# The decode samples' values of a hybrid decoder step in plain fp32, ahead of each group's keys

### Which function is being tuned?

```python
def branch_inputs(x, norm_w, w_in, q_norm_w, k_norm_w):
    xn = rms_norm(x, norm_w)
    z = xn @ w_in
    ...
    v = z[..., o:o + D_ATT].reshape(*lead, N_GROUPS, HEADS_PER_GROUP, HEAD_DIM); o += D_ATT
    ...
    k = rms_norm(k, k_norm_w)
# in reference(), for the 8 decode samples (4 new tokens each; one sample on each core):
        q, k, v, u, ga, gb = branch_inputs(xs, norm_mix_w[l], w_in[l], q_norm_w[l], k_norm_w[l])
        for g, (win, dil) in enumerate(zip(WINDOWS, DILATIONS)):
            new_kv = jnp.stack([k[:, :, g], v[:, :, g]], axis=2)
            ext = jnp.concatenate([caches[g][l].astype(new_kv.dtype), new_kv], axis=1)
            o, lse = window_attn_sample(q[:, :, g], ext[:, :, 0], ext[:, :, 1], win, dil)
```

### What does the change do?

The sample's value unit at the end of each group is replaced by two units. "vs" stands ahead of the group's keys: eight plain fp32 matmuls with the sample's activations (padded to 32 columns) as the stationary operand and the raw, unsplit chunks as the moving one, in four groups of 32 output partitions. "vsum" stands behind the first key unit: one matmul that adds the four parts, from a copy that ScalarE made of the bank. VectorE makes the padded operand and the summing matrix early, its splits of the value chunks wait for "vs", and the tables that place splits, norms and taps by unit are renumbered, some taps earlier.

```diff
 for _i in range(6):
     UNITS.append(("q", _i, [Q0 + _i]))
 for _g in range(NG):
+    UNITS.append(("vs", _g, [KV0[_g] + 2, KV0[_g] + 3]))
     for _x in range(2):
         for _p in range(len(KPIECES[_g])):
             UNITS.append(("k", (_g, _x, _p), [KV0[_g] + _x]))
-    for _b in V_ORDER[_g] + [len(VBLOCKS[_g])]:
+            if (_x, _p) == (0, 0):
+                UNITS.append(("vsum", _g, []))
+    for _b in V_ORDER[_g]:
         UNITS.append(("v", (_g, _b), [KV0[_g] + 2, KV0[_g] + 3]))
     if _g == 0:
         UNITS += [("gb", _j, [GB0 + _j]) for _j in range(KT)]
...
-BY_ACT = ("v", "gb", "ga")
+BY_ACT = ("v", "vs", "vsum", "gb", "ga")
...
-SPLIT_AT = {U_Q + 3: [0], U_Q + 5: [1], U_K0: [2], U_K0 + 1: [3], U_GB + 3: [4], U_GB + 4: [5], U_GB + 7: [6], U_K1 + 2: [7],
-            U_V1 + 3: [8], U_K2: [9], U_K2 + 1: [10], U_K2 + 3: [11]}
-X_SQUARE = {6: 1, 13: 2, U_V0 + 2: 3, U_K1: 4}
-X_FOLD = {7: 1, U_Q + 1: 2, U_GB: 3, U_K1 + 1: 4}
-X_MEAN = {9: 1, U_Q + 3: 2, U_GB + 2: 3, U_K1 + 2: 4}
-X_RSQRT = {10: 1, U_Q + 4: 2, U_GB + 3: 3, U_K1 + 3: 4}
-X_NORM = {9: (0, 0), 10: (0, 1), 13: (1, 0), 14: (1, 1), U_Q + 4: (2, 0), U_Q + 5: (2, 1), U_GB + 4: (3, 0), U_GB + 5: (3, 1),
+SPLIT_AT = {U_Q + 3: [0], U_Q + 5: [1], U_K0: [2], U_K0 + 2: [3], U_GB + 3: [4], U_GB + 4: [5], U_K1: [6], U_K1 + 3: [7],
+            U_V1 + 3: [8], U_K2: [9], U_K2 + 2: [10], U_K2 + 4: [11]}
+X_SQUARE = {6: 1, 13: 2, U_GB: 3, U_K1: 4}
+X_FOLD = {7: 1, U_Q + 1: 2, U_GB + 1: 3, U_K1 + 2: 4}
+X_MEAN = {9: 1, U_Q + 3: 2, U_GB + 3: 3, U_K1 + 3: 4}
+X_RSQRT = {10: 1, U_Q + 4: 2, U_GB + 4: 3, U_K1 + 4: 4}
+X_NORM = {9: (0, 0), 10: (0, 1), 13: (1, 0), 14: (1, 1), U_Q + 4: (2, 0), U_Q + 5: (2, 1), U_GB + 5: (3, 0), U_GB + 6: (3, 1),
           U_V1: (4, 0), U_V1 + 1: (4, 1)}
-X_HI = {11: 0, 15: 1, U_K0 + 1: 2, U_GB + 6: 3, U_V1 + 2: 4}
-X_LO = {12: 0, U_Q: 1, U_K0 + 1: 2, U_GB + 6: 3, U_V1 + 2: 4}
+X_HI = {11: 0, 15: 1, U_K0 + 2: 2, U_GB + 7: 3, U_V1 + 2: 4}
+X_LO = {12: 0, U_Q: 1, U_K0 + 2: 2, U_GB + 7: 3, U_V1 + 2: 4}
 
 TAP_ORDER = [(k, tau) for half in range(2) for tau in range(CW) for k in range(4 * half, 4 * half + 4)]
 
 
 def taps_in(s):
 
-    for to, n in ((KT, 0), (12, 2), (U_Q, 1), (U_K0, 1), (U_V0, 2), (U_GB, 5), (U_K1, 1), (U_V1, 7), (U_K2, 7), (U_V2, 10)):
+    for to, n in ((KT, 0), (12, 2), (U_Q, 1), (U_K0, 1), (U_V0, 2), (U_GB, 6), (U_K1 - 1, 2), (U_V1, 6), (U_K2 - 1, 8), (U_V2, 9)):
         if s < to:
             return n
     return 9
...
+    xsp = perm("xsp", [P, KT, 32])
+    vsq = perm("vsq", [P, GW])
...
+        G.memset(xsp[:, :, :], 0.0).then_inc(s_xsp0, 1)
...
         def values(u):
             kind, (g, b), chunks = UNITS[u]
             kv = [KV_CHUNKS.index(c) for c in chunks]
-            m = P if b < len(VBLOCKS[g]) else DS
-            if m == DS:
-                th, tl = xhi[:, :, :, MS - 1], xlo[:, :, :, MS - 1]
-            elif VBLOCKS[g][b] == "own":
+            if VBLOCKS[g][b] == "own":
                 pe.wait_ge(s_xo, 1)
                 th, tl = xoh, xol
             elif VBLOCKS[g][b] == "before":
...
             else:
                 r, m0 = VBLOCKS[g][b]
                 th, tl = xhi[:, :, r, m0:m0 + P], xlo[:, :, r, m0:m0 + P]
-            out = ps[0:m, u % NBANK, 0:GW]
+            out = bank(u)
             for k in range(KT):
                 c, f = k // 4, slice(k % 4 * GW, (k % 4 + 1) * GW)
                 hi, lo = whi[kv[c] % NW][:, f], wlo[chunks[c] % NRAW][:, f]
...
                 T.matmul(out, th[:, k], lo, start=False, stop=False)
                 mm = T.matmul(out, tl[:, k], hi, start=False, stop=k == KT - 1)
             mm.then_inc(s_unit, 1)
+
+        def sample_values(u):
+
+            kind, g, chunks = UNITS[u]
+            pe.wait_ge(s_xsp, 1)
+            for k in range(KT):
+                if k % 4 == 0:
+                    landed(pe, chunks[k // 4])
+                c = k % 4
+                mm = T.matmul(ps[32 * c:32 * c + 32, u % NBANK, 0:GW], xsp[:, k, :], raw[chunks[k // 4] % NRAW][:, c * GW:(c + 1) * GW],
+                              start=k < 4, stop=k >= 4, skip_group_check=True)
+            mm.then_inc(s_unit, 1)
+
+        def sum_values(u):
+            pe.wait_ge(s_quarters, 1)
+            freed(pe, AT_UNIT["vs", UNITS[u][1]])
+            T.matmul(ps[0:DS, u % NBANK, 0:GW], quarters[:, 0:DS], vsq[:, :], start=True, stop=True).then_inc(s_unit, 1)
 
         def keys(u):
             kind, (g, x, p), chunks = UNITS[u]
...
             elif kind == "v":
                 act.wait_ge(s_unit, u + 1)
                 g, b = i
-                if b < len(VBLOCKS[g]):
-                    A.copy(vblock(VB0[g] + b), bank(u)).then_inc(s_fa, 1)
-                else:
-                    A.copy(vs[:, g, :], ps[0:DS, u % NBANK, 0:GW]).then_inc(s_fa, 1)
+                A.copy(vblock(VB0[g] + b), bank(u)).then_inc(s_fa, 1)
+            elif kind == "vs":
+                act.wait_ge(s_unit, u + 1)
+                A.copy(vsq[:, :], bank(u)).then_inc(s_fa, 1)
+            elif kind == "vsum":
+                act.wait_ge(s_unit, u + 1)
+                A.copy(vs[:, i, :], ps[0:DS, u % NBANK, 0:GW]).then_inc(s_fa, 1)
...
         def split_lo(i):
             n = KV_CHUNKS[i]
             dve.wait_ge(s_hi, i + 1)
+            if i % 4 >= 2:
+
+                dve.wait_ge(s_unit, AT_UNIT["vs", i // 4] + 1)
             V.tensor_tensor(wlo[n % NRAW][:, :], raw[n % NRAW][:, :], whi[i % NW][:, :].bitcast(F32), ALU.subtract).then_inc(s_lo, 1)
 
...
             last.then_inc(s_xn, 1)
+            if (i, half) == (0, 1):
+                dve.wait_ge(s_xsp0, 1)
+                dve.drain()
+                V.tensor_copy(xsp[:, :, 0:DS], xn[:, :, OWN:OS]).then_inc(s_xsp, 1)
 
...
+            if s == U_Q:
+                dve.wait_ge(s_qkw, 48)
+                one = ident[:, :]
+                V.tensor_reduce(quarters[:, :], bass.AP(one.tensor, one.offset, [one.ap[0], [1, DS * NH], [32, 4]]), AX_X, ALU.add).then_inc(s_quarters, 1)
+            if s == U_GB + 2:
...
                 sample_max()
-                one = ident[:, :]
-                V.tensor_reduce(quarters[:, :], bass.AP(one.tensor, one.offset, [one.ap[0], [1, DS * NH], [32, 4]]), AX_X, ALU.add).then_inc(s_quarters, 1)
```

More of the change, by code:

```diff
@@ L275, in build @@
         sem(n) for n in ("s_S", "s_max", "s_P", "s_PT", "s_pta", "s_ptd", "s_O", "s_Pn", "s_ox"))
-    s_SS, s_smax, s_sP, s_sPn, s_sPT, s_spt, s_sO, s_osb, s_pst0, s_quarters = (
-        sem(n) for n in ("s_SS", "s_smax", "s_sP", "s_sPn", "s_sPT", "s_spt", "s_sO", "s_osb", "s_pst0", "s_quarters"))
+    s_SS, s_smax, s_sP, s_sPn, s_sPT, s_spt, s_sO, s_osb, s_pst0, s_quarters, s_xsp0, s_xsp = (
+        sem(n) for n in ("s_SS", "s_smax", "s_sP", "s_sPn", "s_sPT", "s_spt", "s_sO", "s_osb", "s_pst0", "s_quarters", "s_xsp0", "s_xsp"))
     s_h, s_nsq, s_nx, s_nmean, s_nrs, s_zf, s_sil, s_act = (
@@ L309, in width @@
             return NR * (m1 - m0)
-        return GW if kind == "v" else OS
+        return GW if kind in ("v", "vs", "vsum") else OS
     def bank(u, n=None):
@@ L655, in _ @@
                 values(u)
+            elif kind == "vs":
+                sample_values(u)
+            elif kind == "vsum":
+                sum_values(u)
             else:
@@ L1098, in _ @@
                 taps_done += 1
-            if s == U_GB + 1:
+            if s == U_Q:
[3 more added lines that the diff above has]
+            if s == U_GB + 2:
                 dve.wait_ge(s_qblk0, 1)
```

### What does the profiler show before the change?

How to read it: one execution, slowest core, us unless ns; L and a number is a source line. 1 busy time by engine, 2 the same in 40 slices (tenths; PEclk the granted TensorE clock), 3 DMA queues, 4 the chain that set the end, 5 groups by cost and what they waited for, 6 DMA issues and landing times.

```text
span 373.0 us, 7571 instructions; the slowest of 8 cores (365.8 to 373.0 us)
## 1 busy us (share of the span) xinstructions
PE 362.1 (97%) x3070; PEld 350.4 (94%) x3070; DVE 193.2 (52%) x548; ACT 107.8 (29%) x218; POOL 3.6 (1%) x11
## 2 busy tenths in 40 slices
PE   8999899999699999999899999999999999999997
PEld 8999899899699999999779898999999999999997
DVE  1347788955897999999865421543222222210000
ACT  2426358442543434331159142013110101100000
POOL 0000020000000000000000000000000000000000
PEclk9999999999799999999999999999999999999999
DMA  6999996199997063020199955788888898889940
GB/s 177 332 336 315 347 320 246 50 285 317 347 206 233 0 243 120 12 112 3 29 280 332 365 190 166 261 285 285 292 279 306 292 292 291 278 260 294 291 161 15
DMA packets 24313, 86.22 MB, mean 231 GB/s; under 512 B 2948, under 2 KB 5124, under 8 KB 23880
## 3 DMA queue, kind: packets, MB, share of 16 engines
q1 hardware_dynamic: 23992, 85.09, 70.6%
q10 hardware_dynamic: 288, 0.66, 0.7%
HBM read 84.14 MB, written 7.08 MB: 245 GB/s over the span
## 4 chain that ended last, share of the span: by engine, by line
PE 75%; DVE 10%; DMA 9%; DVEq 2%; issue 2%; ACT 1%; ACTq 1%
PE ps L526 51%; DMA raw<-weights 7%; DVE conv L957 4%; PE ps L496 3%; PE ps L498 3%; PE ps L497 3%; PE ps L479 2%; PE ps L481 2%; PE ps L480 2%; DMA xg<-xg 2%; PE ps L456 2%; DVEq L952 2%; DVE xs L909 1%; DVE wlo L889 1%; PE ps L603 1%
## 5 line engine op out<-in xcount | busy, mean ns | idle before, releaser
L526 PE MATMUL ps<-nx,raw 128*128 128x132 f32 x704 | 79.5, 276 | 0.0
L526 PEld LDWEIGHTS ps<-nx,raw 128*128 128x128 f32 x704 | 79.4, 190 | 0.0
L957 DVE SCALAR_TENSOR_TENSOR conv<-ubuf,vec,conv 128x128 f32<-128x128 f32 x240 | 70.7, 347 | 4.8
L526 PE MATMUL ps<-xn,raw 128*128 128x132 f32 x352 | 41.8, 277 | 0.0
L526 PEld LDWEIGHTS ps<-xn,raw 128*128 128x128 f32 x352 | 40.7, 190 | 0.9 <-issue 0.8
L526 PE MATMUL ps<-ax,raw 128*128 128x132 f32 x352 | 39.8, 276 | 0.0
L526 PEld LDWEIGHTS ps<-ax,raw 128*128 128x128 f32 x352 | 39.7, 190 | 0.0
L526 PE MATMUL ps<-xw,raw 128*128 128x162 f32 x256 | 36.2, 301 | 1.5 <-DMA raw<-weights 1.5
L526 PEld LDWEIGHTS ps<-xw,raw 128*128 128x128 f32 x256 | 35.5, 190 | 1.9 <-DVE zb L1017 1.3
L496 PE MATMUL ps<-xhi,whi 128*128 128x344 f32 (+3 forms) x96 | 33.3, 347 | 3.0 <-ACT gates L757 3.0
L479 PE MATMUL ps<-whi,xhi 128*128 128x256 f32 (+1 forms) x120 | 34.6, 289 | 0.0
(11 more groups left out here) (167 smaller groups left out, 440.4 us busy)
## 6 DMA issues: line engine op xcount, KB each, us to landing
raw<-weights SPq DMA_DIRECT2D x127, 512.0 KB, 5.7
kvs<-cache SPq DMA_DIRECT2D x7, 584.0 KB, 6.5
xs<-x SPq DMA_DIRECT2D x4, 896.0 KB, 14.6
raw<-weights SPq DMA_DIRECT2D x8, 384.0 KB, 5.1
kcT<-kcT SPq DMA_DIRECT2D x1, 1152.0 KB, 12.4
vc<-vc SPq DMA_DIRECT2D x1, 1152.0 KB, 16.6
kvs<-cache SPq DMA_DIRECT2D x1, 1016.0 KB, 22.4
xg<-xg ACTq DMA_DIRECT2D x2, 324.0 KB, 6.9
```

What stands on the lines that cost most here:

```text
L526: mm = T.matmul(bank(u), raw[n % NRAW][:, o:o + P], x[:, k, :], start=k == 0, stop=k == nk - 1)
L957: V.scalar_tensor_tensor(dst, src, w, dst, ALU.mult, ALU.add)
```

### What were the times without the change?

| | |
|---|---|
| runs of the kernel before | 373.81 us median (373.15 to 387.25) |
| profiled execution | 374.86 us, span 373.0 us on the slowest core |
| TensorE matmul busy | 362.1 us, 97% of the span |
| VectorE busy | 193.2 us, 52% |
| ScalarE busy | 107.8 us, 29% |
| chain that ended last | TensorE 75%, VectorE 10%, DMA 9% |
| VectorE busy in 120 to 180 us | 9.32 to 9.63 us in each 10 us |
| chunk 37 (second half of the second group's value weights) | issued at 80.31 us |
| weight chunks issued in 55 to 112 us | 16, median 11.7 us from issue to landing |
| DMA share and granted TensorE clock, 90 to 100 us | 1.00 and 0.86 |
| the same, 100 to 110 us | 1.19 and 0.79 |
| the same, 110 to 180 us | 0.01 to 0.76 and 1.00 |

### What was expected?

TensorE was taken as gapless but for two waits, VectorE as the limit ending the third group. TensorE's 3.6 us saving counted only partly; that end coming 2.5 to 3.5 us sooner gave 371.0 us, range 368.3 to 374.0.

### Faster or slower?

The kernel needs nearly the same time, 0.48% more.

The changed kernel takes 375.75 us (median of 8 runs), the kernel before 373.57 us (8 runs): a ratio of 1.0048, interval 1.003 to 1.0067. It is slower by about 1.8 us. Forecast were 371.0 us, faster by 2.8 us. The profiled execution took 375.44 us with a span of 373.4 us.

A forecast was written before the change was run, and what follows sets the result against it.

The forecast's parts named there:

- what follows hangs on the weight loads and the norm of the next block, which come no earlier: First group: TensorE's sample unit goes from 73.71 us, but the work behind it starts no sooner; no direct gain counted.
- The landing of chunk 37: Second group's new unit needs this chunk: issued at 80.31, landing at 92 us by the median of 11.7 us.
- strongest way to the other side: Chunk 37 lands at 96 us or later, second group's keys start 3 us later than idle time hides: 376 us.
- the 3.0 us of idle time: TensorE's wait ahead of the second group's second key unit, said to mostly swallow keys starting about 3 us late.
- The price of the units: Per group on TensorE: new products about 1.1 us plus summing 0.5 us replace 2.8 us, saving 1.2 us.
- The end of the third group: VectorE limits there; eight taps moved forward (about 2.4 us) and 1.6 us of waiting give an end 2.5 to 3.5 us sooner.

### Why was the prediction wrong?

It forecast 371.0 us, 2.8 us faster, where 375.75 us were measured and the kernel is slower by 1.8 us.

**Main cause.** The change had to renumber the tables that place VectorE's work by unit, and the split of the second input block (into the high and low parts that the products need) came to stand behind four taps, the first key unit's normalisation and a weight split that waits for ScalarE. The request for the third input block waits for that split and left 2.0 us later (71.9 us in place of 69.9, median of the cores), out of a DMA queue that was running dry. All weights of the second group are queued behind that block. The third block was split 2.8 us later (98.9 in place of 96.1), and what follows hangs on that split: in the changed kernel the layer norm's first product comes 84.0 us behind it (83.5 to 85.4 on the eight cores), with the second group's new unit taken out 84.2 to 84.8, with its second value chunk asked for earlier 83.5 to 83.6 (four undisturbed cores). This stretch had been 86.2 us before the change, so 2.2 us were won in it and 2.8 lost ahead of it.

The test: with the second block's split moved one slot forward, and nothing else changed, the request left at 68.3 us, 3.6 us sooner, the third block was split 3.9 us sooner, and the undisturbed cores had a median of 366.8 us; the kernel before had 369.1 in the same call, and the changed kernel's profiled execution, in an earlier call, 370.35. So 3.6 us of request time were worth some 2.5 to 3.5 us, about one for one. The later request of the change then cost about 2 us by that ratio, and 2.8 us if the whole delay of the split is counted; both are estimates, and either is enough to turn a gain into the loss of 1.8 us. Part of the 2.3 us by which this kernel beats the one before comes from its request leaving 1.6 us sooner than there. No run puts the request exactly where it was before the change.

**The step that failed** was that in the first group "what follows hangs on the weight loads and the norm of the next block, which come no earlier". It counted this as zero and did not ask whether they would come later; they came 2.8 us later. The diff shows the moved table entry, and VectorE's order shows what now stands ahead of it. The DMA row of the page before (50 GB/s in the slice at 65 to 75 us) shows that the queue was nearly idle there, so that a late request could not be made up.

**The landing of chunk 37**, the second half of the second group's value weights, was mis-sized: request plus the median of 11.7 us gave 92 us. It was 93.4 to 98.6 us, on core 7 requested at 80.1 and there at 98.56, 18.5 us. A median over sixteen loads says nothing of what is queued ahead of this one. The prediction's strongest way to the other side was this chunk landing at 96 us or later, with 376 us. It did land at 97.7 to 98.6 us on four of the eight cores, and the measured time came close to 376, but that agreement is luck: with the chunk asked for ahead of 1.3 MB the wait was gone and the undisturbed cores had 370.65 us, no less; with the second group's new unit taken out altogether TensorE stood idle 5.2 us (core 1) for the input block in its place. Where the block was asked for 3.6 us sooner, the wait for chunk 37 shrank by itself, to 0 to 0.9 us on three of four undisturbed cores and 2.9 on the fourth.

**That the 3.0 us of idle time would "mostly swallow" the later keys** took the end of that idle time as fixed. It moved too, and the second key unit started 7.1 us later, 4.4 us behind even the split block, since the first key unit now began late and took longer: 5.2 us from its first to its last product on core 7, at the lower clock for half of them, where the slowest core before took 3.6. That TensorE was late there did not decide the time: VectorE, whose timeline on core 7 shows no wait from 100.55 us to behind the layer norm's first product, was the limit to 149 us.

**The price of the units** was right: 1.0 us for the eight products, 0.55 for the sum, against 1.1 and 0.5.

**The end of the third group** was forecast to come 2.5 to 3.5 us sooner, with VectorE as the limit. Counted from the third block's split, 2.2 us were won (84.0 us in place of 86.2), somewhat under the forecast, and TensorE no longer waits at the layer norm's first product. The taps moved forward did this: with their numbers as before, TensorE waited 4.4 us for VectorE at that point.

The Trainium skill, page "DMA: Bandwidth & Descriptors", section "Anatomy of one DMA — SWDGE (gpsimd) path", says that a semaphore wait is made by the sequencer that issues a DMA, ahead of sending it, and not by the DMA engines. The traces here agree: the input block's request on SyncE's queue begins within 0.1 us of the end of VectorE's split, at 70.84 behind 70.81 us before the change, at 73.24 behind 73.22 us after it, and the weight requests on that queue follow only behind it.

### What carries over to other kernels?

When a change inserts a slot into a schedule that all engines share, list every request that waits for work in a slot that moved, and look first at those that leave while the DMA queue is nearly empty; here a request 3.6 us earlier made the kernel some 2.5 to 3.5 us faster. A landing time is not request plus a median of the stretch: add up the bytes already asked for. An engine's idle time hides a new wait only if what ends the idle time stays where it was, so before an experiment removes a wait, read what the next gate behind it is, and whether the chain of waits goes through that engine at all.

### What did the runs show of the hardware?

The two cores of a pair (0 and 1, 2 and 3, and so on) do not always get the same service. The second group's first weight chunk was taken up 16.2 and 14.1, 16.1 and 13.0, 13.6 and 16.1, 12.5 and 17.2 us after the request for the third input block in the changed kernel, with the same bytes queued on each core. The later core of each pair (0, 2, 5 and 7) is the one whose first key unit of the second group begins at 98.7 to 99.6 us where the other's begins at 94.3 to 94.7, and the slowest core decides the time. Which of the two it is changes from pair to pair. In the kernel before three of the pairs show the same (12.5 to 12.9 against 15.9 to 16.2 us), the pair of 2 and 3 does not (15.5 and 15.2), and with the second value chunk asked for first the four undisturbed cores all took 15.2 to 16.4 us. The Trainium skill, page "HBM Reference", section "Specifications (TRN2)", says that two cores share the bandwidth of one memory stack, with a share of about 358 GB/s each when both stream; on cores 6 and 7 of the changed kernel 350 and 339 GB/s were moved in 90 to 100 us, a little under that share. No run here tells why one core is ahead.

The granted clock of TensorE was lower where TensorE had waited long: 0.82 in 90 to 100 us and 0.84 in 100 to 110 us after the waits of the slowest core of the changed kernel, 0.66 in 100 to 110 us with the 5.2 us of idle time of the kernel without the second group's unit, and 1.00 in both stretches on core 0 of the kernel before, which had no such wait. With the taps as late as before the change it was 0.67 in 180 to 190 us on core 1, around a wait of 4.4 us, and the span behind that wait was 2.8 us longer. On TensorE a wait of 4 us costs its own length and the slower products behind it: on core 7 of the changed kernel the first ones, 320 columns each, stand 0.27 us apart, which is the lower of the two levels, 1.2 GHz, and the later ones 0.15 us, at 2.4 GHz.
